# The last norm moved from a block of its own into the expert stage's block

**Profiler page.** How to read it: one execution, slowest core, us unless ns; L and a number is a source line. 1 busy time by engine, 2 the same in 40 slices (tenths; PEclk the granted TensorE clock), 3 DMA queues, 4 the chain that set the end, 5 groups by cost and what they waited for, 6 DMA issues and landing times. The chain is left out here.

```text
span 1178.5 us, 16325 instructions
## 1 busy us (share of the span) xinstructions
PE 1056.8 (90%) x5923; PEld 861.3 (73%) x5924; DVE 588.1 (50%) x972; ACT 470.2 (40%) x736; POOL 139.6 (12%) x133
## 2 busy tenths in 40 slices
PE   4999999999999988878999359999999999999960
PEld 4789999998566666537887348888887888888840
DVE  4421532010366563325334555675599966649534
ACT  5421001012466552224222233455368745547324
POOL 0000000000100000000000021312234342223220
PEclk9999999999799998998999669999999999999985
DMA  5324121111440019757222654668799976789438
GB/s 207 126 96 195 55 54 54 55 45 61 121 116 1 1 31 294 200 162 236 112 103 117 229 186 138 206 240 285 235 388 392 381 232 210 262 299 395 124 72 320
DMA packets 104161, 207.34 MB, mean 176 GB/s; under 512 B 12648, under 2 KB 47249, under 8 KB 104075
## 3 DMA queue, kind: packets, MB, share of 16 engines
q1 hardware_dynamic: 96764, 179.89, 43.3%
q0 software_dynamic: 7344, 26.74, 8.8%
HBM read 175.75 MB, written 36.55 MB: 180 GB/s over the span
## 5 line engine op out<-in xcount | busy, mean ns | idle before, releaser
L602 PE MATMUL bank<-xT_hi,w_hi 128*128 128x384 f32 (+1 forms) x432 | 94.7, 327 | 0.0
L602 PE MATMUL bank<-xT_rest,w_hi 128*128 128x384 f32 (+1 forms) x432 | 93.9, 325 | 0.0
L602 PE MATMUL bank<-xT_hi,w_rest 128*128 128x384 f32 (+1 forms) x432 | 93.9, 325 | 0.0
L1788 DVE TENSOR_TENSOR down_rest<-w_down,down_hi 128x2048 fp32r<-128x2048 f32 x32 | 71.9, 2287 | 19.3 <-ACT down_hi L1783 18.4
L1907 POOL DMA_INDIRECT x_rows<-y_out,out_id x24 | 57.6, 2399 | 189.0 <-DVE rows L1962 173.2
L2015 PE MATMUL gate<-gate_hi,rowsT_hi 128*128 128x512 f32 x192 | 77.1, 402 | 0.7 <-ACT rowsT_hi L1921 0.7
L2016 PE MATMUL gate<-gate_rest,rowsT_hi 128*128 128x512 f32 x192 | 77.6, 404 | 0.0
L2050 PE MATMUL y<-down_hi,hidT_hi 128*128 128x512 f32 x192 | 76.9, 401 | 0.0
L2016 PE MATMUL up<-up_rest,rowsT_hi 128*128 128x512 f32 x192 | 75.7, 394 | 0.0
L2015 PE MATMUL up<-up_hi,rowsT_hi 128*128 128x512 f32 x192 | 75.3, 392 | 0.0
L2051 PE MATMUL y<-down_rest,hidT_hi 128*128 128x512 f32 x192 | 74.8, 390 | 0.0
(11 more groups left out here) (278 smaller groups left out, 2056.6 us busy)
## 6 DMA issues: line engine op xcount, KB each, us to landing
w_gate<-in_w_gate SPq DMA_DIRECT2D x16, 2048.0 KB, 12.7
w_up<-in_w_up SPq DMA_DIRECT2D x16, 2048.0 KB, 12.7
w_down<-in_w_down SPq DMA_DIRECT2D x16, 2048.0 KB, 14.0
stage<-in_w_in SPq DMA_DIRECT2D x6, 1536.0 KB, 7.3
k_cache<-in_cache_b_k SPq DMA_DIRECT2D x8, 768.0 KB, 8.2
bias_scratch<-bias_one_row SPq DMA_DIRECT2D x1, 5800.0 KB
mixT<-in_x_prompt SPq DMA_DIRECT2D x8, 512.0 KB, 4.0
x<-in_x_prompt SPq DMA_DIRECT2D x8, 512.0 KB, 4.0
```

The costliest lines, as they stand in the source:

```text
L602: ins = nc.tensor.matmul(bank[3 * (n % 2) + i][:, 0:m], w_tiles(wt, n // CH + 1)[:, k, cols], xt[:, k, c:c + m], start=(k == 0 and x == 0) ...
L1788: self.nc.vector.tensor_tensor(self.rest[which][half][:, k, :], self.raw[which][half][:, k, :], self.hi[which][half][:, k, :].bitcast(F32) ...
```

**Old kernel.**

- median of 3 runs: 1181.03 us (1180.49 to 1184.51)
- the profiled execution's own time: 1180.3 us
- its span in the profile: 1178.5 us
- TensorE busy: 1056.8 us, 90% of the span
- VectorE busy: 588.1 us, 50%
- ScalarE busy: 470.2 us, 40%
- mean granted clock of TensorE: 0.95

**Task.**

```python
def rmsnorm(x, g):
    xf = x.astype(jnp.float32)
    y = xf * lax.rsqrt(jnp.mean(xf * xf, axis=-1, keepdims=True) + RMS_EPS)
    return (y * g.astype(jnp.float32)).astype(x.dtype)
...
        yp = yp + hier_moe(rmsnorm(yp, norm_ffn[l]), ...)
        ys = ys + hier_moe(rmsnorm(ys, norm_ffn[l]), ...)
...
    y_prompt = rmsnorm(yp, norm_final)
    y_sample = rmsnorm(ys, norm_final)
```

**Modification.**

`finish` and its block are gone. Its instructions stand at the end of each engine's part of the expert block. Its tiles lie in the weight tiles of set 0: four x1 tiles in w_gate0, four in w_up0, one in w_down0, with the norm's weights and the squares beside it. SyncE loads the norm's weights when the expert before the last is done, and the x1 tiles when the last scatter-add has landed. ScalarE computes one root of a constant ahead of the rows.

```diff
--- before.py
+++ after.py
@@ -1842,6 +1842,21 @@
 
         HID_PARTS = ((0, 1), (1, FT))
 
+
+        spare = [moe.raw[n][0][:, :, :].rearrange("p k f -> p (k f)") for n in moe.names]
+        x1 = [spare[t // 4][:, D * (t % 4):D * (t % 4) + D] for t in range(TT)]
+        norm_g, squares = spare[2][:, D:2 * D], spare[2][:, 2 * D:3 * D]
+        stats = p.sb("statsf", [P, TT, 3])
+        eps = p.sb("epsf", [P, 1])
+        eps_set = p.sem("eps_setf")
+        g_loaded = p.sem("g_loadedf")
+        x_loaded = [p.sem(f"x_loadedf{t}") for t in range(TT)]
+        out_stored = p.sem("out_storedf")
+        squared = p.sem("squaredf")
+        rooted = p.sem("rootedf")
+        inverted = p.sem("invertedf")
+        scaled = p.sem("scaledf")
+
         def expert_loops(eng, block_step):
 
             def one(pair, half, last):
@@ -1877,6 +1892,19 @@
                     moe.load(sp, "up", 2 * pair + half, half)
                     sp.wait_ge(downed, end)
                     moe.load(sp, "down", 2 * pair + half, half)
+
+            before_last = sp.value_load(ends[0:1, NE - 1:NE], min_val=1, max_val=MAXB)
+            sp.wait_ge(downed, before_last)
+            sp.dma_start(norm_g, io["norm_final"].partition_broadcast(P)).then_inc(g_loaded, 16)
+            total = sp.value_load(ends[0:1, NE:NE + 1], min_val=NE, max_val=MAXB)
+            sp.wait_ge(y_stored, 16 * total)
+            for t in range(TT):
+                n = tokens(t)
+                sp.dma_start(x1[t][0:n, :], io["x1"][P * t:P * t + n, :]).then_inc(x_loaded[t], 16)
+            for t in range(TT):
+                sp.wait_ge(scaled, t + 1)
+                sp.dma_start(io["y"][t], x1[t][0:tokens(t), :]).then_inc(out_stored, 16)
+            sp.wait_ge(out_stored, 16 * TT)
 
         @block.gpsimd
         def _(pool):
@@ -1951,6 +1979,18 @@
             rows_hi(FIRST, 0)
             rows_hi(FIRST, 1)
             expert_loops(act, block_step)
+
+            act.wait_ge(eps_set, 1)
+            nc.scalar.activation(stats[:, 0, 1:2], eps[:, :], ACT.Sqrt, bias=eps[:, :]).then_inc(rooted, 1)
+            for t in range(TT):
+                n = tokens(t)
+                act.wait_ge(x_loaded[t], 16)
+                if t:
+                    act.wait_ge(squared, t)
+                nc.scalar.activation(squares[0:n, :], x1[t][0:n, :], ACT.Square, accum_out=stats[0:n, t, 0:1]).then_inc(squared, 1)
+                act.wait_ge(squared, t + 1)
+                act.wait_ge(rooted, t + 1)
+                nc.scalar.activation(stats[0:n, t, 1:2], stats[0:n, t, 0:1], ACT.Sqrt, bias=eps[0:n, :], scale=1.0 / D).then_inc(rooted, 1)
 
         @block.vector
         def _(dve):
@@ -1998,7 +2038,17 @@
             rows_lo(FIRST, 0)
             rows_lo(FIRST, 1)
             fetch(1)
+            nc.vector.memset(eps[:, :], EPS).then_inc(eps_set, 1)
             expert_loops(dve, block_step)
+
+            dve.wait_ge(g_loaded, 16)
+            for t in range(TT):
+                n = tokens(t)
+                dve.wait_ge(rooted, t + 2)
+                nc.vector.reciprocal(stats[0:n, t, 2:3], stats[0:n, t, 1:2]).then_inc(inverted, 1)
+                dve.wait_ge(inverted, t + 1)
+                nc.vector.scalar_tensor_tensor(out=x1[t][0:n, :], in0=x1[t][0:n, :], scalar=stats[0:n, t, 2:3], in1=norm_g[0:n, :],
+                                               op0=ALU.mult, op1=ALU.mult).then_inc(scaled, 1)
 
         @block.tensor
         def _(pe):
@@ -2057,64 +2107,6 @@
                         ins.then_inc(downed, 1)
 
 
-def finish(nc, io, keep):
...
-        @block.sync
-        def _(sp):
-            for t in range(TT):
-                n = tokens(t)
-                sp.dma_start(x1[0:n, t, :], io["x1"][P * t:P * t + n, :]).then_inc(x_loaded[t], 16)
-                if t == 0:
-                    sp.dma_start(norm_g[:, :], io["norm_final"].partition_broadcast(P)).then_inc(g_loaded, 16)
-            for t in range(TT):
-                sp.wait_ge(scaled, t + 1)
-                sp.dma_start(io["y"][t], x1[0:tokens(t), t, :]).then_inc(y_stored, 16)
-            sp.wait_ge(y_stored, 16 * TT)
-        @block.scalar
-        def _(act):
-            act.wait_ge(eps_set, 1)
-            for t in range(TT):
-                n = tokens(t)
-                act.wait_ge(x_loaded[t], 16)
-                if t:
-                    act.wait_ge(squared, t)
-                nc.scalar.activation(squares[0:n, :], x1[0:n, t, :], ACT.Square, accum_out=stats[0:n, t, 0:1]).then_inc(squared, 1)
-                act.wait_ge(squared, t + 1)
-                nc.scalar.activation(stats[0:n, t, 1:2], stats[0:n, t, 0:1], ACT.Sqrt, bias=eps[0:n, :], scale=1.0 / D).then_inc(rooted, 1)
-        @block.vector
-        def _(dve):
-            step = stepper(dve, dve_step)
-            nc.vector.memset(eps[:, :], EPS).then_inc(eps_set, 1)
-            dve.wait_ge(g_loaded, 16)
-            for t in range(TT):
-                n = tokens(t)
-                x = x1[0:n, t, :]
-                dve.wait_ge(rooted, t + 1)
-                step(nc.vector.reciprocal(stats[0:n, t, 2:3], stats[0:n, t, 1:2]))
-                nc.vector.scalar_tensor_tensor(out=x, in0=x, scalar=stats[0:n, t, 2:3], in1=norm_g[0:n, :],
-                                               op0=ALU.mult, op1=ALU.mult).then_inc(scaled, 1)
...
@@ -2206,7 +2198,6 @@
             mix_out(nc, io, keep)
         if upto >= 5:
             experts(nc, io, keep)
-            finish(nc, io, keep)
 _OUTS = [("y_prompt", (1, SEQ, D)), ("y_sample", (NB, NT, D)),
```

**Forecast.** The prediction took a wait, then the transfers, to bound the kernel's end. Savings of 5.6 + 1.2 + 0.5 = 7.3 us from 1181.0 gave 1173.7 us, range 1171.6 to 1175.8.

**Outcome.** The edit saved 0.61% of the run time.

The changed kernel took 1173.62 us (median of 7 runs, 1171.28 to 1176.73) against 1180.49 us for the kernel before (7 runs, 1178.00 to 1184.83). The ratio is 0.9939, 95% interval 0.9921 to 0.9957: faster by 6.9 us, and the predicted time was 1173.7. Measured once more later, beside 23 runs of the kernel before at 1180.17 us, it took 1175.80 us (12 runs, 1169.84 to 1181.10), ratio 0.9961, interval 0.9941 to 0.9981. The two intervals overlap; from one end to the other they run from a gain of 2.2 us to one of 9.3.

The account below looks back on a forecast made before the run.

Parts of the forecast that it names:

- The loads start 5.6 us earlier: Border before the norm: SyncE waits for the last scatter-add alone, taking out 1151.6 - 1146 = 5.6 us on the end-setting path.
- 1.2 us for the norm vector's 0.5 MB and 0.5 us for fuller first slices: Final stretch: vector loaded earlier saves 1.2 us at 420 GB/s; unqueued second tile and earlier table load save 0.5 us.
- The last gather may still be moving, but its bytes are nearly over, so nothing is charged for it: At the first x1 loads: the unused gather's bytes nearly end when the loads' first bytes come; charged nothing.
- Both together: 7.3 us: Whole change: 5.6 + 1.2 + 0.5 = 7.3 us saved, so 1181.0 - 7.3 = 1173.7 us.
- TensorE idle, ScalarE and VectorE only pace single tiles; the bytes end it: Final norm: transfers at about 420 GB/s, not engines, bound the tail; the remaining 8.9 MB need some 21 us.
- Longer code at the loops' ends could cost more than the block did: After the loops: code fetches of, say, 3 us on three engines in turn give about 1183 us; slower had chance 0.02.

**Why the prediction was right, and which step of it missed.**

The prediction was 1173.7 us; the kernel took 1173.62, and 1175.80 when measured again, which is at the upper end of the range of 1171.6 to 1175.8. The main cause is shown: the last norm no longer stands behind the end of the expert block, where GpSimd waits for its last gather and then drains for 4.23 us. With a block of its own put back for the norm, and every other part of the change kept, the kernel took 1179.37 us, 0.9990 of the kernel before (0.9976 to 1.0003).

Below, "the last stretch" is the time from the issue of the last scatter-add to the end of the span: 39.2 us before, 34.2 and 31.7 us in two profiles of the changed kernel.

- **The loads start 5.6 us earlier.** Right in size: 5.9 us in one profile and 6.1 in the second. The 5.6 came of rounding up; 1139.31 + 6.2 is 1145.5 and not 1146, so the prediction's own rows give 6.1. It put the wait down to one block ending and another beginning, without saying what in it takes the time. It is 1.3 us for the last gather (leaving it out of the kernel before brought the loads from 12.3 to 11.0 us after the last scatter-add, and the median from 1180.17 to 1178.76 us) and 4.2 us of drain on GpSimd (with the loads of the changed kernel made to wait for the gather, but not for the drain, they came 7.8 us after the scatter-add, 4.5 earlier than before); some 0.4 us is left for the engines' exchange of words.
- **1.2 us for the norm vector's 0.5 MB and 0.5 us for fuller first slices.** Right as a sum, but the reason given for the 0.5 does not hold. Where no gather is beside them, the loads and all behind them take 25.2 us (norm in a block of its own again), 25.1 (loads waiting for the gather) and 25.0 (last gather left out), against 26.9 us in the kernel before and in the same without its last gather: 1.7 to 1.9 us. The bytes on the queue are 8.91 MB instead of 9.44, which is 1.3 us at 420 GB/s. The prediction let the first stores fill the slices of 1.1 us at 260 to 384 GB/s. Those slices end 5.1 us after the first load, and the first store is issued 8.0 us after it before, and 7.1 or 8.8 us after it in the changed kernel. What made them slow stood among the loads: they are gone where the norm vector is loaded ahead (411, 392 and 396 GB/s with the norm in a block of its own), and back, at 279 to 380 GB/s, when the vector's load alone was put back behind the first tile and the table load left ahead (the changed kernel's first profile, which the gather disturbed as much, has 293, 408 and 408 there). The profiles do not say why. Nor is this the 0.5 us by itself: about as much is lost again 4 to 6 us after the first store's issue, where the rate falls to 252, 279 and 320 GB/s with the norm in a block of its own, and to 294 and 392 before. What makes up the 0.4 us beyond the bytes was not isolated, nor what of it is the table load's.
- **The last gather may still be moving, but its bytes are nearly over, so nothing is charged for it.** This step missed. Before, the gather had landed before any load was issued. Now it is the loads' neighbour: the first tile is ready 5.7 us after its load's issue in one profile and 4.0 in another, against 3.5 to 3.6 where no gather is beside it, and from the first load to the end it takes 27.8 and 25.5 us against 25.1. By these two profiles it costs 0.4 to 2.7 us. The Trainium skill, "DMA: Bandwidth & Descriptors", section "Queues, rings and completion order", says that a transfer engine takes packets in turn from every queue that has work for it. The traces fit this, as the first tile is late only where GpSimd's gather is under way, but they do not show the turns themselves.
- **Both together: 7.3 us.** By profiles, 5.9 + 1.7 - 2.7 = 4.9 (measured 39.2 - 34.2 = 5.0) and 6.1 + 1.7 - 0.4 = 7.4 (measured 39.2 - 31.7 = 7.5). By medians 6.9 and 4.4 us. The sum left out the gather and took the earlier start 0.3 to 0.5 us too short, and the kernel before came out 0.5 us faster beside the changed one than the 1181.0 that the sum started from. That the first median agrees to 0.1 us is partly luck.
- **TensorE idle, ScalarE and VectorE only pace single tiles; the bytes end it.** The rate bears this out in the main. Once up, it is about 400 to 440 GB/s through most of the stretch; it gets there in the fifth slice of the kernel before, not the third, and falls to 294 once. The profile's own chain of the kernel before, the work that ended last followed back, reads otherwise. Its last tiles are VectorE's:

```profile
1168.74 1.28 DVE x1f L2114
...
1170.13 1.28 DVE x1f L2114
```

From 1160.4 on VectorE goes from tile to tile at 1.4 us each and sets when the last store is issued, at 1171.43. But the queue is so far behind by then that it moves 406 to 434 GB/s for 4.6 us more, and the last store lands 6.7 us after its issue. An earlier last store would have stood behind the same bytes. This is argued from the rates: no variant had a faster VectorE. A test of the bytes, the norm vector's load put back behind the first tile, was disturbed by the gather (28.6 us from the load to the end) and prices nothing.
- **Longer code at the loops' ends could cost more than the block did.** It did not: the first load follows the last scatter-add's landing within 0.02 us.

Making the loads wait for the gather, without the drain, gave 1174.36 us and a last stretch of 32.9 us, which lies between the changed kernel's two profiles (31.7 and 34.2). What the loads lose by starting beside the gather, they gain by starting early, as far as one profile of the one and two of the other can tell.

**What to carry to other kernels.**

Where one stage ends on an engine that issues indirect transfers, read that engine's sequencer at the block's end before costing the border: here two lines, a wait for a transfer that nobody reads (1.3 us) and a drain (4.2 us), were most of the 5.9 us by which the loads start earlier. Let the next stage wait for the one transfer it depends on. Then ask what the freed transfers now meet: time given back by an earlier start can be lost again beside a neighbour that used to be over, here 0.4 to 2.7 us beside the last gather.

**What the runs showed of the hardware that was not expected.**

GpSimd's drain at a block's end has no fixed length. At the ends of two earlier blocks of the kernel before, where GpSimd had last run small memsets, it is short, and in the norm's block, where GpSimd did nothing, shorter still:

```profile
L128 POOLq DRAIN  x1: 179/179/179, 1.7 to 1.7; - x1
...
L1331 POOLq DRAIN  x1: 293/293/293, 533.4 to 533.4; - x1
...
L2062 POOLq DRAIN  x1: 40/40/40, 1151.6 to 1151.6; - x1
```

Behind the expert stage's indirect transfers it is 4.15 to 4.23 us in every profile, even though the last of them had already landed and whether or not the last gather was there. What it does in that time is open.

In one of two profiles of the changed kernel one transfer engine's worth of work (a busy share of 0.06 to 0.07 of the sixteen, 25 to 29 GB/s) went on for some 3 us after the rest had finished, and the span ended with it. From the last store's issue to the end it still took 7.1 us, no longer than without such a trail. The profile with the norm vector's load put back behind the first tile has a short trail of the same kind (slices of 26 and 8 GB/s), and the five profiles in which no gather ran beside the loads have none. So it is seen only with the gather in the profiles at hand (two of three with it), but eight of them do not settle it. The Trainium skill, "DMA: Bandwidth & Descriptors", section "Latency and other measured facts", says that two of the sixteen engines are usually slower in traces and gives the rings of GpSimd's transfers as a guess at the reason; which engine trailed is in no view here.

The last scatter-add was issued anywhere from 1134.6 to 1142.4 us over the eight profiles, 0.7% of the span, though the kernels differ only around and behind it and by a branch at the gather. A change of 5 us at the end is read from the stretch it acts on, not from the difference of two spans.
